# Forget gate of a hybrid decoder layer: high and low weight parts side by side in one stationary operand

**Trace summary.** One profiled execution on the slowest core, in us unless ns is written; L12 is line 12 of the kernel. 1 busy time (PEld: TensorE's weight loads), 2 busy tenths in 40 slices (PEclk: granted clock), 3 DMA queues, 4 the chain that ended last, 5 costly groups with the idle time before them and its releaser, 6 DMA issues.

```text
span 1109.7 us, 15312 instructions
## 1 busy us (share of the span) xinstructions
PE 1074.0 (97%) x4964; PEld 890.6 (80%) x4964; DVE 626.4 (56%) x1049; ACT 514.2 (46%) x930; POOL 10.5 (1%) x31
## 2 busy tenths in 40 slices
PE   9999999999999799999998997999999999999897
PEld 8888888888888587888887775888888888888786
DVE  5554445444222778797979788555445445333745
ACT  6533333333222547686869745433333334333636
POOL 1000000000020000000000000000000000000000
PEclk9999999999999899999999998999999999999999
DMA  5333332333223232232312121333333334444002
GB/s 172 115 95 95 97 100 85 104 97 100 98 95 95 58 94 67 68 77 70 81 53 63 51 76 57 101 95 95 96 100 88 104 114 132 152 137 137 1 19 76
DMA packets 102195, 100.23 MB, mean 90 GB/s; under 512 B 7600, under 2 KB 85744, under 8 KB 102160
## 3 DMA queue, kind: packets, MB, share of 16 engines
q1 hardware_dynamic: 102160, 99.77, 30.6%
HBM read 94.44 MB, written 2.10 MB: 87 GB/s over the span
## 4 chain that ended last, share of the span: by engine, by line
PE 81%; DVE 8%; ACT 7%; issue 3%; DVEq 0%; ACTq 0%; POOL 0%; POOLq 0%
PE bank L1292 25%; PE bank L1294 25%; PE bank L1293 25%; DVE acc L873 1%; PE bank L1555 1%; DVE scratch L892 1%; ACT scratch L610 1%; PE bank L1540 1%; DVE xT L897 1%; DVE w_r L853 1%; PE bank L1312 1%; ACT scratch L608 1%; DVE big L1011 1%; ACT big L596 1%; PE bank L1588 1%
## 5 line engine op out<-in xcount | busy, mean ns | idle before, releaser
L853 DVE TENSOR_TENSOR w_r<-w_raw,w_r 128x512 fp32r<-128x512 f32 x332 | 225.8, 690 | 377.0 <-ACT w_r L477 376.7
L477 ACT ACTIVATE w_r<-w_raw 128x512 fp32r<-128x512 f32 x332 | 205.3, 629 | 415.1 <-PE bank L1294 409.6
L1292 PE MATMUL bank<-xg,w_r 128*128 128x512 f32 x890 | 350.2, 393 | 1.8 <-DVE xg L879 1.4
L1293 PE MATMUL bank<-xg,w_r 128*128 128x512 f32 x890 | 346.9, 390 | 0.0
L1294 PE MATMUL bank<-xg,w_r 128*128 128x512 f32 x890 | 346.7, 390 | 0.0
L1292 PEld LDWEIGHTS bank<-xg,w_r 128*128 128x128 f32 x890 | 167.4, 188 | 38.8 <-DVE xg L879 3.8
L1294 PEld LDWEIGHTS bank<-xg,w_r 128*128 128x128 f32 x890 | 167.3, 188 | 35.3
L1293 PEld LDWEIGHTS bank<-xg,w_r 128*128 128x128 f32 x890 | 167.5, 188 | 34.4 <-issue 0.5
L1292 PE MATMUL bank<-big,w_r 128*128 (+1 forms) x416 | 163.0, 392 | 3.4 <-DVE big L999 2.2
L1294 PE MATMUL bank<-big,w_r 128*128 (+1 forms) x416 | 161.9, 389 | 0.0
L1293 PE MATMUL bank<-big,w_r 128*128 (+1 forms) x416 | 161.9, 389 | 0.0
(11 more groups left out here) (174 smaller groups left out, 975.4 us busy)
## 6 DMA issues: line engine op xcount, KB each, us to landing
w_raw<-in_ffn_w_gate SPq DMA_DIRECT2D x88, 256.0 KB, 2.8
w_raw<-in_ffn_w_up SPq DMA_DIRECT2D x88, 256.0 KB, 2.8
w_raw<-in_ffn_w_down SPq DMA_DIRECT2D x88, 256.0 KB, 2.7
w_raw<-in_w_in SPq DMA_DIRECT2D x36, 256.0 KB, 2.9
scratch<-in_w_ple_gate SPq DMA_DIRECT2D x16, 256.0 KB, 3.3
w_raw<-in_w_in SPq DMA_DIRECT2D x24, 128.0 KB, 2.3
big<-big SPq DMA_DIRECT2D x24, 128.0 KB, 2.2
scratch<-in_x SPq DMA_DIRECT2D x4, 512.0 KB, 7.2
```

The source lines that it names most:

```text
L477: act.activation(w_slot(0, slot, 0, 4 * P), w_raw[:, slot, :], ACT.Copy).then_inc(w_hi, 1)
L853: dve.tensor_tensor(w_slot(1, slot, 0, 4 * P), w_raw[:, slot, :], plain(w_slot(0, slot, 0, 4 * P)), SUB).then_inc(w_lo, 1)
L1292: pe.matmul(dst, w_hi_ap, m_hi, start=start, stop=False, skip_group_check=True)
L1293: pe.matmul(dst, w_lo_ap, m_hi, start=False, stop=False, skip_group_check=True)
```

**Starting point.**

| What | Value |
|---|---|
| time, median of 3 runs | 1111.85 us |
| the profiled execution, its own time | 1111.42 us |
| its span in the trace | 1109.7 us |
| TensorE matmuls busy | 1074.0 us (97%) |
| VectorE busy | 626.4 us (56%) |
| ScalarE busy | 514.2 us (46%) |
| idle of ScalarE that line 1032's result ends | 1.92 us |
| idle of TensorE ahead of the mixer's first product (start 379.35 us) | 3.86 us |
| idle of TensorE ahead of the norm's sums before that (start 374.01 us) | 2.00 us |
| idle of TensorE ahead of the first transposes of the values (start 432.34 us) | 0.30 us |

**Reference program.**

```python
def token_mixer(h, w_in, b_forget, ...):          # h is (1, 512, 1024), already normalised
    proj = h @ w_in                               # six blocks of 512 columns, then 8 columns for the gate
    ...
    f_logit = proj[..., o[6]:o[7]] + b_forget     # (1, 512, 8)
    fcum = cumsum(log_sigmoid(f_logit), axis=1)   # enters the logits of the forgetting heads
    ...
```

**Modification.** The low part of the eight weight columns goes into columns 32 to 39 of the same 128-column operand whose columns 0 to 7 hold the high part. TensorE runs this operand on the high and on the low data, two passes a chunk. The bank then holds the high part's rows at partitions 0 to 7 and the low part's at 32 to 39. VectorE copies the latter to the scratch tile `fl`, adds the former to it, and then scales as before; the product of low weights with low data is now included. GpSimd clears one operand in place of two.

```diff
-        wf_r = [big[:, 30:32, :], big[:, 32:34, :]]
+        wf_r = big[:, 30:32, :]
+        wf_cols = wf_r.rearrange("p a (k n) -> p (a k) n", n=P)
+        wf_part = [wf_cols[:, :, 32 * i:32 * i + HEADS] for i in range(2)]
...
-            for p in range(2):
-                pool.memset(plain(wf_r[p]), 0.0).then_inc(wf_zero, 1)
+            pool.memset(plain(wf_r), 0.0).then_inc(wf_zero, 1)
...
-                        act.activation(wf_r[0].rearrange("p a (k n) -> p (a k) n", n=P)[:, :, 0:HEADS], wf_raw,
-                                       ACT.Copy).then_inc(wf_hi, 1)
+                        act.activation(wf_part[0], wf_raw, ACT.Copy).then_inc(wf_hi, 1)
...
-                        dve.tensor_tensor(cols[1], wf_raw, plain(cols[0]), SUB).then_inc(wf_lo, 1)
+                        dve.tensor_tensor(wf_part[1], wf_raw, plain(wf_part[0]), SUB).then_inc(wf_lo, 1)
...
-                dve.tensor_tensor(fz, bank[3][0:HEADS, :], rms[0:HEADS, 0, :], MUL).then_inc(f4_ready, 1)
+                dve.tensor_copy(fl, bank[3][32:32 + HEADS, :]).then_inc(f_half, 1)
+                dve.wait_ge(f_half, 1)
+                dve.tensor_tensor(fz, bank[3][0:HEADS, :], fl, ADD).then_inc(f_half, 1)
+                dve.wait_ge(f_half, 2)
+                dve.tensor_tensor(fz, fz, rms[0:HEADS, 0, :], MUL).then_inc(f4_ready, 1)
...
-                            last = product(bank[3][:, :], wf[0][:, k, :], wf[1][:, k, :], xg[:, 0, k, :], xg[:, 1, k, :],
-                                           k == 0, k == DC - 1)
+                            for part in range(2):
+                                last = pe.matmul(bank[3][:, :], wf_cols[:, k, :], xg[:, part, k, :], start=k == 0 and part == 0,
+                                                 stop=k == DC - 1 and part == 1, skip_group_check=True)
```

More of the change, by code:

```diff
@@ L215, in build @@
             "wf_zero", "wf_hi", "wf_lo", "f_done", "f_step", "f_act", "f4_ready"))
+        f_half = sem("f_half")
         hold_ready, qk_hi, qk_lo, v_t, v_hi, v_lo = map(sem, (
@@ L621, in mixer_start @@
                     if j == EARLY:
-                        act.wait_ge(wf_zero, 2)
+                        act.wait_ge(wf_zero, 1)
                         act.wait_ge(wf_loaded, 16)
-                        act.activation(wf_r[0].rearrange("p a (k n) -> p (a k) n", n=P)[:, :, 0:HEADS], wf_raw,
-                                       ACT.Copy).then_inc(wf_hi, 1)
+                        act.activation(wf_part[0], wf_raw, ACT.Copy).then_inc(wf_hi, 1)
                 factor(N_MIX_PRE, 0, bank[2], D)
@@ L1017, in mixer_start @@
                         dve.wait_ge(wf_hi, 1)
-                        cols = [w.rearrange("p a (k n) -> p (a k) n", n=P)[:, :, 0:HEADS] for w in wf_r]
-                        dve.tensor_tensor(cols[1], wf_raw, plain(cols[0]), SUB).then_inc(wf_lo, 1)
+                        dve.tensor_tensor(wf_part[1], wf_raw, plain(wf_part[0]), SUB).then_inc(wf_lo, 1)
                 dve.memset(scan_ones, 1.0).then_inc(f_step, 1)
@@ L1435, in mixer_start @@
                         pe.wait_ge(wf_lo, 1)
-                        wf = [w.rearrange("p a (k n) -> p (a k) n", n=P) for w in wf_r]
                         for k in range(DC):
-                            last = product(bank[3][:, :], wf[0][:, k, :], wf[1][:, k, :], xg[:, 0, k, :], xg[:, 1, k, :],
-                                           k == 0, k == DC - 1)
+                            for part in range(2):
+                                last = pe.matmul(bank[3][:, :], wf_cols[:, k, :], xg[:, part, k, :], start=k == 0 and part == 0,
+                                                 stop=k == DC - 1 and part == 1, skip_group_check=True)
                         last.then_inc(f_done, 1)
```

**Forecast.** The prediction took tile 0's first score matmul, waiting on the forget chain through ScalarE's queue, as the bound: 1111.85 + 1.35 (longer chain) + 1.7 (clock loss) = 1114.9 us, range 1112.7 to 1116.0.

**Outcome.** The kernel needs nearly the same time, 0.35% more.

The changed kernel takes 1114.98 us, the median of 6 runs (1113.40 to 1116.11), against 1110.99 us for the kernel before on the same chip (1109.93 to 1111.87). The ratio is 1.0035, with a 95% interval of 1.0026 to 1.0045. The profiled execution took 1113.62 us, the second shortest of the six; its span is 1111.9 us.

A forecast was written before the change was run, and what follows sets the result against it.

The forecast's parts named there:

- the eight removed passes: TensorE ahead of tile 0's first score matmul: about 1.8 us less work, none of it expected in the time.
- the vector work would lengthen the chain: VectorE's forget chain: an added copy and sum, about 0.68 us each, start the first score about 1.35 us later.
- TensorE's idle time would grow to 4.8 us and the clock fall: Ahead of tile 0's first scores: idle 1.65 + 1.8 + 1.35 = 4.8 us, then matmuls at half speed.
- the 2 us of the forecast for the half-speed clock: TensorE behind the first-score wait: 4 to 5 us of matmuls at half speed lose about 2 us.
- about 1.7 us of these 2 us would stay: Where TensorE next waits, only 0.3 us of slack, so about 1.7 us of the clock loss stays.
- The strongest way to the other side: Line 646 released by something other than the forget chain; vector work hides, 1.8 us counts: 1110.1 us; no separate chance given.

**Why the prediction was right, and where its sum was not.**

The kernel became slower, as forecast, and 1114.98 us was measured where 1114.9 us was predicted. That the numbers are so close is luck. Two errors in the sum offset each other, and it started from 1111.85 us, 0.86 us above the 1110.99 us that six runs of the kernel before gave: the predicted growth was 3.05 us, the measured one 3.99 us between the medians.

The main cause is a wait chain that VectorE made longer, joined with TensorE's clock. The product's two halves have to be added on VectorE, a copy and a sum of 0.68 us each, and TensorE's first scores wait for them. With filler matmuls that kept the granted clock at 1.00 in the two idle times concerned (ahead of the first scores, and at about 600 us in the first head of the last pair), 1.42 us was left in the trace and the kernel took 1111.93 us against 1111.30 us before; without them it took 1114.98 us against 1110.99 us.

The delays below are counted in each trace from the same mark, the sums of squares for the mixer's norm just ahead of the gate's product; a head's sums are TensorE's cumulative sums for that head.

- That the eight removed passes (about 1.8 us of TensorE) would give nothing back: right. With two passes and the old vector chain, which leaves out the low weights' product, TensorE reached the same wait earlier, idled 3.46 us instead of 1.65 us, and the kernel took 1112.80 us, more than the 1111.26 us of before.
- That the vector work would lengthen the chain by about 1.35 us and that the first scores would be late by that: right, at 1.43 us. With the vector work alone added and three passes kept, they were 1.42 us late. An operation on eight partitions took what one on 128 took: 0.68 us for 8x512, and 0.68 to 0.69 us for 128x512 in the same traces. The Trainium skill, "VectorE: DVE Perf Modes", section "The TRN2 errata — SBUF-src ops pay a fixed extra latency per instruction", gives (N + 151) / 0.96 ns for a float32 `tensor_tensor` add of N elements; for 512 that makes 691 ns. The trace agrees within 2%: the sum of the two halves took 679 ns, and the scaling behind it 682 ns.
- That TensorE's idle time would grow to 4.8 us and the clock fall: right, 4.90 us, and the granted clock at 0.50 to 0.53 from 422 to 428 us. The first scores took 3.23 us instead of 1.74 us and the projections behind them 6.04 us instead of 5.55 us, which is 1.98 us, near the 2 us of the forecast for the half-speed clock.
- That about 1.7 us of these 2 us would stay, since TensorE had only 0.3 us of slack where it next waits: this step failed. The first head's sums came 2.91 us late and the second head's 2.15 us; less the 1.43 us of the chain, 1.48 us were left at the first and 0.72 us at the second. Between the two TensorE had waited 0.48 us for VectorE before the change (at 442.50 us, ahead of the first weighting of values). In the changed kernel TensorE arrived later and did not wait, and the distance from the start of the matmul before shrank from 0.88 to 0.23 us. The slack was counted at the next wait only, and not through the whole first head.
- Missing from the sum: a second fall of the clock at about 600 us, where TensorE waits for the low parts of the last values. It costs 1.11 us in the changed kernel's trace (the eighth head's sums came 3.30 us late, the seventh's 2.19 us). TensorE idles 2.25 us there in both kernels; the profile before the change shows a clock of 1.00 behind it, the changed kernel's 0.50 from 602 to 604 us. Seven filler matmuls there took the loss out of the trace.

In the trace the sum is thus 1.43 + 0.72 + 1.11 = 3.3 us (3.30 at the eighth head), against 3.9 us by the ratio of the runs (interval 2.9 to 5.0). The prediction had 1.35 + 1.7 = 3.05 us. The strongest way to the other side, that the first scores were released by something else and the vector work hidden, did not occur: with the vector work alone the first scores moved by 1.42 us.

What stays open is why the clock falls at about 600 us in one kernel and not in the other. The profiles of four kernels show the fall: the changed kernel, the same with 18 filler matmuls ahead of the first scores, the one with two passes and the old vector chain, and the one with three passes and the longer chain. The kernel before does not show it; the idle time is 2.25 us in all five. What differs is the moment of arrival, 1.4 to 2.2 us later from the common mark. A delay by itself, without any change to the forget gate, was not tried.

Nor is it ruled out that such a fall comes in some executions of one kernel and not in others, as each kernel was profiled once. Behind an idle time of 2.00 us at about 1040 us, which no edit touched, the clock fell in one of eight profiles (the changed kernel with filler matmuls at 600 us alone) and held in seven. Of 51 executions of the kernel before that were measured beside the experiments, four took 1114.70 to 1114.94 us, at a mean granted clock of 0.986; the others lie at 0.990 and 0.992 and took at most 1112.07 us. Where the clock fell in those four was not traced. The control, the kernel before with the seven matmuls at 600 us, took 0.9996 (0.9985 to 1.0006) of its time, too wide to exclude that the kernel before loses something there in some runs.

**What to carry to other kernels.**

A pass taken off an engine that then waits is no gain, and when that wait gets longer it can cost: ask what releases the next instruction, and what the granted clock did behind idle times of that length elsewhere in the traces, knowing that the same length can go either way. Where a narrow product is packed to save TensorE passes, the extra recombination is paid at full vector price, 0.68 us for eight rows, on a path that may be the critical one. When two profiles are compared, lay them on a mark just ahead of the change, since stretches elsewhere can differ by as much as one part of the effect, here 1.14 us, and compare the granted clock in those stretches too.

**What the runs showed of the hardware.**

- TensorE's granted clock fell to half after idle times of 2.25 us (with one of 1.04 us shortly ahead), 3.07, 3.46 and 4.90 us, and held through 1.65 us. Through the same 2.25 us it held in the kernel before, and behind 2.00 us at about 1040 us it fell in one profile and held in seven. So the length of the idle time alone did not decide. The Trainium skill, "TensorE: Matmul & The Clock Gate", section "What's actually happening", says that the array's clock has two levels, 1.2 and 2.4 GHz, and is set by how busy TensorE has been recently; the granted clock of 0.50 and 1.00 in the stretches agrees.
- Work whose result nobody reads can pay: 18 matmuls in the wait ahead of the first scores took the changed kernel from 1.0035 to 1.0018 of the time of the kernel before, and 25 at two places to 1.0007.
- Stretches that no edit touched differed between profiles: from the last norm's sums ahead of the second feed-forward layer to the sums of that layer's own norm (668.78 to 697.10 us before) it took 28.32 us in the kernel before and 27.37 us in the changed kernel with both idle times filled. The granted clock averaged 0.57 from 668 to 680 us in the first and 0.72 in the second, behind the same 3.27 us of idle time.
